# Decode attention over a paged latent cache: two small products and one weighing step change places in the unit loop

**Profile.** The page is one execution under the profiler, slowest core; times in us unless marked ns, Lnnn a source line. Parts: engine busy times, 40 slices in busy tenths (PEclk is TensorE's granted clock), DMA queues, the critical chain, the costliest instruction groups (busy, mean ns, idle before and its releaser), DMA issues.

```text
span 1545.8 us, 28307 instructions
## 1 busy us (share of the span) xinstructions
PE 1471.9 (95%) x12149; PEld 1352.0 (87%) x12149; DVE 678.0 (44%) x984; ACT 466.5 (30%) x867; POOL 613.0 (40%) x277
## 2 busy tenths in 40 slices
PE   7989997889999999999999999998989999999997
PEld 6867764555999999999999998987679999999997
DVE  4677767886354300342122454326676420044112
ACT  5325544434233211222231111104733321122322
POOL 2312214443346634556334333231025563465541
PEclk9999998999999999999999999998999999999999
DMA  5236845774245345443443672558924435435321
GB/s 160 77 105 200 294 144 205 290 299 172 72 146 209 136 164 190 138 162 136 145 154 134 202 258 98 193 171 272 317 99 140 153 141 186 163 136 183 117 82 56
DMA packets 124059, 258.80 MB, mean 167 GB/s; under 512 B 7256, under 2 KB 104680, under 8 KB 117696
## 3 DMA queue, kind: packets, MB, share of 16 engines
q1 hardware_dynamic: 117824, 219.73, 41.5%
q0 software_dynamic: 6144, 37.75, 6.5%
HBM read 249.87 MB, written 95.58 MB: 223 GB/s over the span
## 4 chain that ended last, share of the span: by engine, by line
PE 88%; DVE 6%; issue 2%; ACT 2%; DMA 1%; POOL 0%; SPq 0%; DVEq 0%; ACTq 0%
PE ps L554 23%; PE ps L558 23%; PE ps L555 23%; PE ps L866 4%; PE ps L765 2%; PE ps L812 1%; PE ps L1078 1%; PE ps L887 1%; PE ps L780 1%; PE ps L1112 1%; DVE KT L1596 1%; PE ps L1098 1%; ACT sc L2319 1%; PE ps L979 1%; PE ps L1070 1%
## 5 line engine op out<-in xcount | busy, mean ns | idle before, releaser
L2372 POOL TENSOR_TENSOR whl<-wraw,whl 128x2048 fp32r<-128x2048 f32 (+5 forms) x128 | 448.9, 3516 | 528.4 <-ACT whl L2007 509.9
L554 PE MATMUL ps<-hA,whl 128*128 128x260 f32 x1216 | 322.7, 286 | 5.1 <-POOL hA L2372 4.2
L555 PE MATMUL ps<-hA,whl 128*128 128x260 f32 x1216 | 318.1, 283 | 0.0
L2007 ACT ACTIVATE whl<-wraw 128x2048 fp32r<-128x2048 f32 (+3 forms) x126 | 184.3, 1483 | 424.2 <-PE ps L558 398.6
L554 PE MATMUL ps<-uT,whl 128*128 128x260 f32 x1024 | 268.4, 283 | 0.0
L555 PE MATMUL ps<-uT,whl 128*128 128x260 f32 x1024 | 266.3, 281 | 0.0
L558 PE MATMUL ps<-hA,whl 128*128 128x260 f32 x1216 | 247.0, 285 | 0.0
L554 PEld LDWEIGHTS ps<-hA,whl 128*128 128x128 f32 x1216 | 230.8, 190 | 8.8 <-issue 5.1
L555 PEld LDWEIGHTS ps<-hA,whl 128*128 128x128 f32 x1216 | 231.3, 190 | 0.1
L558 PE MATMUL ps<-uT,whl 128*128 128x260 f32 x1024 | 206.8, 283 | 0.0
L555 PEld LDWEIGHTS ps<-uT,whl 128*128 128x128 f32 x1024 | 193.3, 189 | 0.0
(11 more groups left out here) (311 smaller groups left out, 2089.5 us busy)
## 6 DMA issues: line engine op xcount, KB each, us to landing
out_ds<-in_state SPq DMA_DIRECT2D x32, 2047.0 KB, 10.5
wraw<-in_w_up SPq DMA_DIRECT2D x32, 1024.0 KB, 5.6
wraw<-in_w_down SPq DMA_DIRECT2D x32, 1024.0 KB, 5.1
wraw<-in_w_qkv SPq DMA_DIRECT2D x18, 1024.0 KB, 5.1
out_ds<-in_state SPq DMA_DIRECT2D x8, 2044.0 KB, 12.7
dv<-in_state SPq DMA_DIRECT2D x36, 256.0 KB, 5.5
dv<-q_scratch SPq DMA_DIRECT2D x6, 1024.0 KB, 5.6
wraw<-in_w_omla SPq DMA_DIRECT2D x4, 1024.0 KB, 11.4
```

The source lines that it names most:

```text
L554: pe.matmul(ps[:, 2 * u + a, 0:HALF], hi(k), rhs(k, 0)[:, c], start=first, stop=False)
L555: pe.matmul(ps[:, 2 * u + a, 0:HALF], hi(k), rhs(k, 1)[:, c], start=False, stop=False)
L2007: ins = act.activation(dst(0), src, ACT.Copy)
L2372: return pool.tensor_tensor(dst, src, hi.bitcast(F32), ALU.subtract)
```

**Old kernel.**

| what | value |
|---|---|
| time, median of 3 runs | 1548.21 us (1547.77 to 1548.94) |
| the profiled execution's own time | 1547.67 us |
| span of the profile | 1545.8 us |
| TensorE busy | 1471.9 us (95%) |
| VectorE busy | 678.0 us (44%) |
| ScalarE busy | 466.5 us (30%) |
| GpSimd busy | 613.0 us (40%) |
| chain that ended last, TensorE's share | 88% |

**Computes.**

```python
def mla_sample(x, ckv_pool, kpe_pool, page_table, ...):
    ckv_past = ckv_pool[page_table].reshape(B, past, MLA_KV_LORA)      # 8 x 4096 x 256
    kpe_past = kpe_pool[page_table].reshape(B, past, MLA_ROPE)         # 8 x 4096 x 32
    q_lat = jnp.einsum("bthn,chn->bthc", q_nope, w_uk)
    s_past = jnp.einsum("bthc,bkc->bhtk", q_lat, ckv_past) + jnp.einsum("bthr,bkr->bhtk", q_pe, kpe_past)
    s_new = ...                                                        # the token's own row
    p = jax.nn.softmax(jnp.concatenate([s_past, s_new], axis=-1) * scale, axis=-1)
    o_lat = jnp.einsum("bhtk,bkc->bthc", p[..., :past], ckv_past) + jnp.einsum("bhtk,bkc->bthc", p[..., past:], c_kv)
    o = jnp.einsum("bthc,chv->bthv", o_lat, w_uv).reshape(B, T, MLA_HEADS * MLA_VDIM)
    return o @ w_o, c_kv, k_pe
```

**Modification.** In TensorE's loop, turn_latent (odd u) and sum_rows (even u) are called after the unit's scores and ahead of spread_max, where they stood behind unit_values before. In VectorE's loop, weigh_rows is called ahead of row_max, where it stood behind over_rows before. Nothing is computed differently. In the last steps, u = 16 and u = 17, there are no scores and no maxima, so at u = 16 sum_rows(7) now stands ahead of unit_values(15).

```diff
@@ TensorE @@
             for u in range(NU + 2):
                 if u < NU:
                     unit_scores(u)
+                if u >= 3 and u % 2:
+                    turn_latent((u - 3) // 2)
+                if u >= 2 and u % 2 == 0:
+                    sum_rows((u - 2) // 2)
+                if u < NU:
                     spread_max(u)
                 if u == 0:
                     warm(2, 1)
                 if 1 <= u <= NU:
                     unit_values(u - 1)
-                if u >= 3 and u % 2:
-                    turn_latent((u - 3) // 2)
-                if u >= 2 and u % 2 == 0:
-                    sum_rows((u - 2) // 2)
                 if u == NU:
@@ VectorE @@
                     latent_out((u - 4) // 2)
                 if u >= 3 and u % 2:
                     weights((u - 3) // 2)
+                if u >= 2 and u % 2 == 0 and u <= NU:
+                    weigh_rows((u - 2) // 2)
                 if u < NU:
                     row_max(u)
                 if u < NU - 1:
                     turn_group(2 * u + 3)
                 if u < NU:
                     over_rows(u)
-                if u >= 2 and u % 2 == 0 and u <= NU:
-                    weigh_rows((u - 2) // 2)
```

**Estimate beforehand.** TensorE's own sequence was taken to bound the unit loop, VectorE's key transposes close behind. A loop gain of 8.3 us less 2.0 at the last step gave 6.3 us, so 1542.0 us, between 1539.0 and 1545.3.

**Outcome.** Run time stayed within half a per cent, down by 0.29%.

The kernel with the change takes 1541.06 us (median of 14 runs) where the kernel before takes 1547.24 us (median of 14 runs as well). The ratio is 0.9971 with a 95% interval of [0.9958, 0.9985], so the change makes the kernel faster by about 4.5 us (2.3 to 6.5). The two medians lie 6.2 us apart and the two means 4.6 us, both inside this interval. Single executions spread by 0.5% (before) and 1.2% (after) along with TensorE's granted clock, so small differences are judged here by ratios and by stretches inside the traces.

The account below looks back on a forecast made before the run.

Parts of the forecast that it names:

- TensorE's own order bounds the loop: In the unit loop TensorE's own sequence sets the pace, with VectorE's key transposes close behind.
- the products fill the idle stretch: After each unit's scores, the moved products run in TensorE's 0.79 us idle wait for the maxima.
- the next scores then wait for the key transposes: Behind an even unit, the next scores depend on the key transpose ending at 307.41 us, limiting the gain to 0.57 us.
- the last step would pay: At the loop's end the row sum, ahead of the last values, makes TensorE wait for weighed rows; loss 2.0 us.
- The gathers had to run faster: Gathers, at 304 GB/s and DMA share 0.81, must go about 8% faster, which may cost some gain.
- The way to a slower kernel: Late operands stall TensorE before every maximum: some 1.0 us in 13 units, about 1555 us; chance of slower 0.05.
- Even units: predicted gain 0.57 us: Row sum moves into the idle stretch and its wait goes; about 0.57 us saved per even unit, not 0.94.
- Odd units: predicted gain 0.72 us: Latent product (1.06 us) fills the 0.79 us gap and delays the maxima's product some 0.5; about 0.72 us saved.
- The allowance for waiting: In odd units, the 0.72 us saving was estimated after a little waiting.
- the 1.00 us that the weighing takes at the end: At the last step weighed rows were ready only at 383.82 us after 1.00 us of weighing; last values began at 382.21.
- 8.3 - 2.0 = 6.3 us: Net gain: loop 7 x 0.57 + 6 x 0.72 = 8.3 us, less 2.0 at the last step; later TensorE work passes it on.

**Why the prediction came out near the measured time, and which of its steps were off.**

**The main cause.** The kernel is faster because TensorE's two small products per token now run in the 0.79 us in which it used to stand idle behind each unit's scores. An odd unit fell from 8.40 to 7.54 us and an even one from 8.02 to 7.68 us, and the loop became 7.51 us shorter. Of that, 3.33 us were lost again at its last step, where the row sum has no scores to hide behind. The remaining 4.2 us agree with the measured ratio of 0.9971 [0.9958, 0.9985], which is 4.5 us. With the last row sum alone put back behind the values, the last step took 11.03 us in place of 14.06, and the ratio to the kernel before was 0.9936 [0.9917, 0.9955].

**What the prediction had right.** It said that TensorE's own order bounds the loop, that the products fill the idle stretch, that the next scores then wait for the key transposes, and that the last step would pay. All four show in the trace: the idle 0.79 us is gone, the scores behind an even unit wait 0.32 us for the transposes, and the last row sum waits 2.43 us for the weighed rows. The gathers had to run faster, at 323 GB/s in place of 304 in the same stretch, and cost the loop nothing there. The way to a slower kernel that it named, operands that come late, showed in small: TensorE waited about 0.4 us for the weighed rows in each of seven even units and not at all for the latent product's operands in the odd ones, where 1.0 us in 13 units had been feared.

**Even units: predicted gain 0.57 us, measured 0.34 (8.02 to 7.68).** The prediction took it that the weighed rows would be ready when the scores end. They were not: VectorE waited 1.05 us for the weights that ScalarE forms behind its placing of the probabilities. Weighing in front of the row maximum also held back that maximum and the key transposes behind it, which started 4.97 us behind the scores' start in place of 4.75; the next scores wait for these transposes, so this is what the even unit lost. With ScalarE's weights formed ahead of the placing, the even unit took 7.47 us, nearly the predicted 8.02 - 0.57 = 7.45. The lateness comes from the two moves together: with the row sum moved alone, the odd unit stays long, the weighed rows are ready in time, and the even unit also takes 7.47 us.

**Odd units: predicted gain 0.72 us, measured 0.86.** The allowance for waiting was not needed. The latent product follows the scores at once and the maxima's product follows it at once.

**The last step: predicted loss 2.0 us, measured 3.33.** This was the worst of the terms. The wait in front of the row sum was foreseen. What was not foreseen is that TensorE, after standing idle for 2.43 us, ran the last values at a granted clock of 0.55, near the lower of its two levels (1.2 GHz, not 2.4), so that they took 3.42 us and not 1.94: 1.48 us more. The other 1.85 us are about what was foreseen. GpSimd, ScalarE and the DMA were all at rest when the clock reached 0.50, so it was not work beside the values that lowered it. With the last row sum put back, TensorE stood idle for 1.09 us only, the clock stayed at 1.00, and the values took 1.93 us. The Trainium skill, in "TensorE: Matmul & The Clock Gate", section "What's actually happening", says that the clock follows how busy the array has been lately; the trace agrees as far as the two levels and the fall behind the idle stretch go (1.00 before 2.43 us of idle time, and 0.50 from 0.35 us behind its end on).

**Why the weighed rows come so late there.** The prediction named the 1.00 us that the weighing takes at the end, and gave no reason; elsewhere in the loop before it took 0.14 us. The reason is GpSimd. The weighing reads two operands from the buffer memory, and in each kernel in which it met GpSimd's 4.7 us split of the projection's weights it ended 0.01 to 0.02 us behind that split, whether it had begun 0.98 or 1.89 us earlier. With the split held back until the rows were weighed, the weighing took 0.16 us. The Trainium skill, in "SBUF — State Buffer", section "Who interferes with whom", says that a VectorE instruction with two SBUF inputs contends with a GpSimd instruction that reads SBUF and that the later one blocks; these runs agree.

**The halves of the change.** The latent product moved alone gave 1541.7 us, ratio 0.9963 [0.9945, 0.998]; the row sum and the weighing moved alone gave 1546.57 us, ratio 1.0004 [0.9989, 1.0019]. So the row sum's move earns 3.66 us in the loop by itself and loses 3.32 at the last step, and the change as it stands owes its gain to the latent product; with the last row sum put back, the row sum's move pays too (0.9936 against 0.9963 for the latent product alone, whose intervals overlap; in the traces' loop and last step together 7.2 us against 4.9).

**The sum.** 8.3 - 2.0 = 6.3 us were predicted, where the stretches of the traces (the loop and its last step) give 7.5 - 3.3 = 4.2. The measured median of 1541.06 us lies close to the 1542.0 us of the forecast partly by luck: the kernel before measured 1547.24 us over 14 runs, 1 us under the 1548.21 from which the forecast was counted, and the 6.2 us between the two medians are more than the stretches give. A second estimate comes from the granted clock: over the 73 executions of the kernel before, the changed one and the four variants of it that were run more than once, a straight line with one slope for all (about 1.05 us for each 0.001 of the mean clock) leaves a scatter of only 0.7 us. At equal clock, which leaves out most of what a fall of the clock itself costs, the changed kernel is by this estimate 5.5 us shorter than the one before, and the one with the last row sum put back 7.2 us. Without the 1.48 us that the fall of the clock costs, the stretches give 7.51 - 1.85 = 5.7 us for the first, and for the second, where the clock does not fall, 7.2. What is left open: why the granted clock fell in one case behind 1.57 us of idle time (to 0.56 over the last values, the row sum moved alone) and not in another behind 1.94 us (1.00 behind it, GpSimd's split held back).

**What to carry to other kernels.**

A small product that depends on nothing new can be put into the time in which TensorE waits for a reduction, and it earns about that idle time (0.86 us here for 0.79), or less where another engine's work is the next to be waited for (0.55 us in the even units, with the row sum ready in time); check on the trace that its operands are ready when the idle time begins, for otherwise the engine's order turns a free slot into a new wait. Look at the first and last pass of the loop apart: where the work that hid the product is missing, keep the old order. When a tiny VectorE operation lasts long in one place only, see whether it ends together with a GpSimd instruction.

**What the runs showed of the hardware that was not expected.**

- After idle stretches of 2.43 us (twice) and 1.57 us in front of the last row sum, the last values took 2.95 to 3.42 us; after waits of 1.09 us they took 1.93. The fall can come late: with ScalarE's weights formed first, TensorE stood idle for 2.43 us, ran the row sum and the first values at 1.00, and the clock fell to 0.50 only about 1.3 us behind the idle stretch, so that the values took 2.95 us.
- VectorE's lowest bias and weighing, 0.18 and 0.16 us by themselves, took 0.73 to 1.20 and 0.98 to 1.89 us beside GpSimd's split (the wait shows as their own duration, not as idle time in front of them), while VectorE's operations between them that read one operand from PSUM kept their 0.16 and 0.39 us. With the split held back, later VectorE operations on small tiles met it instead: one took 1.45 us in place of 0.23, and a pair 2.42 us in place of 0.37.
